# Delta rule: the inverse kept as 64 by 64 blocks in half-width tiles

## What was changed

The first six levels never leave the two 64 by 64 diagonal blocks of a system. These blocks are now kept in tiles of half the width, the upper block on partitions 0 to 63 and the lower on 64 to 127 of the same columns, eight systems to a bank. Each product of a system becomes two products of 64 by 64 by 64 (`blocks`), one per half of the partitions. The block of `A` between the halves is kept apart (`AT_across`), and the last level uses it alone (`across`). The last of the six levels writes its result into the whole `XT`, whose lower left part is cleared and whose upper right part the last level writes. Masks and identity of half width are copied once at the start of the stage. The diff, cut to its core:

```diff
-            t += tiles_of("x0", 4, "act")
+            t += tiles_of("x0", 2, "act")
             for n in range(1, len(LEVELS)):
-                t += [("t1", 4 * n + g, "act") for g in range(4)]
-                for g in range(4):
+                t += [("t1", 2 * n + b, "act") for b in range(2)]
+                for b in range(2):
                     if n < len(LEVELS) - 1:
-                        t += [("u", 4 * n + g, "dve")]
-                    t += [("ut", 4 * n + g, "dve")]
+                        t += [("u", 2 * n + b, "dve")]
+                    t += [("ut", 2 * n + b, "dve")]
...
-        DT, DB, AT, attnT, X, XT = scr(8), scr(9), scr(5), scr(2), scr(6), scr(7)
-        T1, ATl = scr(8), scr(9)
+        DT, DB, attnT, XT_whole = scr(8), scr(9), scr(2), scr(7)
+        DN_SIDE = P // 2
+        DN_IN_SIDE = len(LEVELS) - 1
+        dn_halves = dn_up, dn_down = slice(0, DN_SIDE), slice(DN_SIDE, P)
+
+        def of_side(x):
+            return x.rearrange("p (m n) -> p m n", n=DN_SIDE)
+
+        AT, AT_across, X, XT, T1, ATl = (of_side(scr(b, D, D * n)) for b, n in ((5, 0), (5, 1), (6, 0), (6, 1), (8, 0), (9, 0)))
+        dn_ident = small[:, 384:384 + DN_SIDE]
+        dn_side_level = small[:, 448:448 + DN_IN_SIDE * DN_SIDE // 2].bitcast(BF16).rearrange("p (n c) -> p n c", n=DN_IN_SIDE)
...
+            def blocks(bank, lhsT, rhs, b):
+
+                for c in range(H):
+                    for rows_ in dn_halves:
+                        mm = e.matmul(of_side(bank)[rows_, c, :], lhsT[rows_, H * b + c, :], rhs[rows_, H * b + c, :], start=True, stop=True)
+                mm.then_inc(psum_ready, 1)
+
+            def across(bank, lhsT, rhs, b, from_, to):
+
+                for c in range(H):
+                    mm = e.matmul(of_side(bank)[to, c, :], lhsT[from_, H * b + c, :], rhs[from_, H * b + c, :], start=True, stop=True)
+                mm.then_inc(psum_ready, 1)
+
+            XT_ = m16(XT_whole)
+            for b in range(2):
+                pe.wait_ge(sem("dn_xt"), 2 * b + 2)
+                pe.wait_ge(*bank_free("dn", "x0", b))
+                bank = of_side(bank_of("dn", "x0", b))
+                for c in range(H):
+                    for rows_ in dn_halves:
+                        mm = e.matmul(bank[rows_, c, :], XT[rows_, H * b + c, :], ident[rows_, rows_], start=True, stop=True)
                 mm.then_inc(psum_ready, 1)
             for n in range(1, len(LEVELS)):
-                for g in range(4):
-                    pe.wait_ge(sem("dn_level"), 4 * (n - 1) + g + 1)
+                for b in range(2):
+                    if n < DN_IN_SIDE:
+                        pe.wait_ge(sem("dn_level"), 2 * (n - 1) + b + 1)
                     if n == 1:
-                        pe.wait_ge(*taken("dn", "x0", g))
+                        pe.wait_ge(*taken("dn", "x0", b))
                     else:
-                        pe.wait_ge(*taken("dn", "ut", 4 * (n - 1) + g))
-                    pe.wait_ge(*bank_free("dn", "t1", 4 * n + g))
-                    bank = bank_of("dn", "t1", 4 * n + g)
-                    for c in range(4):
-                        m = 4 * g + c
-                        mm = e.matmul(bank[:, c * P:(c + 1) * P], A_[:, m, :], X_[:, m, :], start=True, stop=True)
-                    mm.then_inc(psum_ready, 1)
-                for g in range(4):
-                    pe.wait_ge(*taken("dn", "t1", 4 * n + g))
-                    if n < len(LEVELS) - 1:
-                        pe.wait_ge(*bank_free("dn", "u", 4 * n + g))
-                        bank = bank_of("dn", "u", 4 * n + g)
-                        for c in range(4):
-                            m = 4 * g + c
-                            mm = e.matmul(bank[:, c * P:(c + 1) * P], XT_[:, m, :], T1_[:, m, :], start=True, stop=True)
-                        mm.then_inc(psum_ready, 1)
-                    pe.wait_ge(*bank_free("dn", "ut", 4 * n + g))
-                    bank = bank_of("dn", "ut", 4 * n + g)
-                    for c in range(4):
-                        m = 4 * g + c
-                        mm = e.matmul(bank[:, c * P:(c + 1) * P], T1_[:, m, :], XT_[:, m, :], start=True, stop=True)
-                    mm.then_inc(psum_ready, 1)
+                        pe.wait_ge(*taken("dn", "ut", 2 * (n - 1) + b))
+                    pe.wait_ge(*bank_free("dn", "t1", 2 * n + b))
+                    bank = bank_of("dn", "t1", 2 * n + b)
+                    if n < DN_IN_SIDE:
+                        blocks(bank, ATl, X, b)
+                    else:
+                        across(bank, AT_across, X, b, dn_up, dn_down)
+                for b in range(2):
+                    pe.wait_ge(*taken("dn", "t1", 2 * n + b))
+                    if n < DN_IN_SIDE:
+                        pe.wait_ge(*bank_free("dn", "u", 2 * n + b))
+                        blocks(bank_of("dn", "u", 2 * n + b), XT, T1, b)
+                    pe.wait_ge(*bank_free("dn", "ut", 2 * n + b))
+                    bank = bank_of("dn", "ut", 2 * n + b)
+                    if n < DN_IN_SIDE:
+                        blocks(bank, T1, XT, b)
+                    else:
+                        across(bank, T1, XT_[:, :, dn_down], b, dn_down, dn_up)
...
             for n in range(1, len(LEVELS)):
-                for g in range(4):
-                    act.wait_ge(psum_ready, job("dn", "t1", 4 * n + g))
-                    bank = bank_of("dn", "t1", 4 * n + g)
+                rows_ = slice(0, P) if n < DN_IN_SIDE else dn_down
+                for b in range(2):
+                    act.wait_ge(psum_ready, job("dn", "t1", 2 * n + b))
                     if n == 1:
-                        act.wait_ge(sem("dn_attn"), g + 1)
-                    a.copy(T1[:, 512 * g:512 * (g + 1)], bank).then_inc(act_took, 1)
+                        act.wait_ge(sem("dn_attn"), b + 1)
+                    a.copy(T1[rows_, H * b:H * (b + 1), :], of_side(bank_of("dn", "t1", 2 * n + b))[rows_, :, :]).then_inc(act_took, 1)
                     act.wait_ge(act_took, act_reads.next())
...
+            for x in dn_halves:
+                v.tensor_copy(dn_side_level[x, :, :], level[x, 0:DN_IN_SIDE, x]).then_inc(dve_step, 1)
+                dve.wait_ge(dve_step, dve_steps.next())
+                v.tensor_copy(dn_ident[x, :], ident[x, x]).then_inc(dve_step, 1)
+                dve.wait_ge(dve_step, dve_steps.next())
...
-                v.tensor_tensor(AT[:, x], bank, DB[:, x], ALU.mult).then_inc(dve_took, 1)
+                these, b16 = slice(4 * i, 4 * i + 4), m16(DB)
+                for dst, rows_, cols_ in ((AT, dn_up, dn_up), (AT, dn_down, dn_down), (AT_across, dn_up, dn_down)):
+                    last = v.tensor_tensor(dst[rows_, these, :], m16(bank)[rows_, :, cols_], b16[rows_, these, cols_], ALU.mult)
+                    if dst is AT:
+                        last.then_inc(dve_step, 1)
+                        dve.wait_ge(dve_step, dve_steps.next())
+                last.then_inc(dve_took, 1)
                 dve.wait_ge(dve_took, dve_reads.next())
 
-                lv = level[:, 0, :].unsqueeze(1).broadcast_to([P, 4, P])
-                idb = ident[:, :].unsqueeze(1).broadcast_to([P, 4, P])
-                a4, x4 = m16(AT)[:, 4 * i:4 * i + 4, :], m16(XT)[:, 4 * i:4 * i + 4, :]
-                v.tensor_tensor(x4, a4, lv, ALU.mult).then_inc(sem("dn_at"), 1)
+                def four_of(mask):
+                    return mask.unsqueeze(1).broadcast_to([P, 4, DN_SIDE])
+                v.tensor_tensor(XT[:, these, :], AT[:, these, :], four_of(dn_side_level[:, 0, :]), ALU.mult).then_inc(sem("dn_at"), 1)
                 dve.wait_ge(sem("dn_at"), done("dn_at"))
-                v.tensor_tensor(x4, idb, x4, ALU.subtract).then_inc(sem("dn_xt"), 1)
+                v.tensor_tensor(XT[:, these, :], four_of(dn_ident), XT[:, these, :], ALU.subtract).then_inc(sem("dn_xt"), 1)
                 dve.wait_ge(sem("dn_xt"), done("dn_xt"))
+
             def level_part(n):
-                for g in range(4):
-                    lv = level[:, n, :].unsqueeze(1).broadcast_to([P, 4, P])
+                for b in range(2):
+                    lv = dn_side_level[:, n, :].unsqueeze(1).broadcast_to([P, H, DN_SIDE])
                     if n >= 2:
-                        dve.wait_ge(psum_ready, job("dn", "t1", 4 * (n - 1) + g))
-                    v.tensor_tensor(m16(ATl)[:, 4 * g:4 * g + 4, :], m16(AT)[:, 4 * g:4 * g + 4, :], lv, ALU.mult).then_inc(sem("dn_level"), 1)
+                        dve.wait_ge(psum_ready, job("dn", "t1", 2 * (n - 1) + b))
+                    x = slice(H * b, H * (b + 1))
+                    v.tensor_tensor(ATl[:, x, :], AT[:, x, :], lv, ALU.mult).then_inc(sem("dn_level"), 1)
                     dve.wait_ge(sem("dn_level"), done("dn_level"))
 
             level_part(1)
@@ -1496,19 +1526,28 @@
                 x = slice(512 * i, 512 * (i + 1))
                 dve.wait_ge(*taken("dn", "qk", i))
```

(72 more changed lines are left out.)

## The program it belongs to

```python
def chunked_gated_delta_rule(q, k, v, g, beta):
    ...
    decay = jnp.exp(jnp.where(causal, gc[..., :, None] - gc[..., None, :], -jnp.inf))
    k_beta = k * beta[..., None]
    a_mat = jnp.where(strict, jnp.einsum('bhnid,bhnjd->bhnij', k_beta, k) * decay, 0.0)
    rhs = jnp.concatenate([v * beta[..., None], k_beta * jnp.exp(gc)[..., None]], axis=-1)
    sol = lax.linalg.triangular_solve(a_mat + jnp.eye(c, dtype=jnp.float32), rhs,
                                      left_side=True, lower=True, unit_diagonal=True)
    u, w = sol[..., :dv], sol[..., dv:]
    ...
    _, o = lax.scan(step, state0, xs)
```

## The kernel as it stood

| what | before |
|---|---|
| time, median of 3 runs (lowest to highest) | 2887.25 us (2885.67 to 2889.5) |
| the profiled execution's own time | 2886.76 us |
| its span | 2885.2 us |
| TensorE matmul busy, share of the span | 2706.9 us, 94% |
| VectorE busy, ScalarE busy | 1523.7 us, 921.5 us |
| mean granted TensorE clock | 0.973 |
| TensorE busy from 160.62 to 171.34 us (one level of the inverse) | 10.72 of 10.72 us |
| VectorE, ScalarE busy in the same stretch | 8.73 us, 5.54 us |
| granted clock from 148.60 to 160.62, from 160.62 to 171.34 us | 0.91, 1.00 |
| DMA share from 148.60 to 182.06 us | 0.00 to 0.01 |

### One profiled run, no edit

The page is one execution under the profiler, slowest core; times in us unless marked ns, Lnnn a source line. Parts: engine busy times, 40 slices in busy tenths (PEclk is TensorE's granted clock), DMA queues, the critical chain, the costliest instruction groups (busy, mean ns, idle before and its releaser), DMA issues.

```text
span 2885.2 us, 40050 instructions
## 1 busy us (share of the span) xinstructions
PE 2706.9 (94%) x16152; PEld 1978.2 (69%) x16152; DVE 1523.7 (53%) x1940; ACT 921.5 (32%) x1035; POOL 254.8 (9%) x294
## 2 busy tenths in 40 slices
PE   8999999999899999998899999999975899999998
PEld 8896444444775444444887888878864788898787
DVE  7876111111773111111777656676599665577755
ACT  4533111110541111110544443454331354353442
POOL 2000000000000000000020000226055000012000
PEclk9999999999999999999999999999987899999999
DMA  9305999999739999999833555355530355542550
GB/s 323 114 1 196 420 421 422 422 422 418 249 115 370 421 422 422 422 422 411 258 100 121 189 189 154 117 178 188 179 98 1 132 177 188 160 146 74 190 190 15
DMA packets 261834, 681.92 MB, mean 236 GB/s; under 512 B 10984, under 2 KB 183280, under 8 KB 211008
## 3 DMA queue, kind: packets, MB, share of 16 engines
q1 hardware_dynamic: 255520, 652.37, 60.5%
q0 software_dynamic: 6176, 27.60, 2.8%
HBM read 678.88 MB, written 1.05 MB: 236 GB/s over the span
## 4 chain that ended last, share of the span: by engine, by line
PE 68%; DVE 15%; SPq 10%; DMA 4%; issue 2%; ACT 2%; DVEq 0%; ACTq 0%
PE psum L649 11%; PE psum L1844 10%; SPq L1794 9%; PE psum L665 7%; PE psum L392 7%; PE psum L376 6%; PE psum L650 6%; PE psum L1869 4%; DMA ring<-moe_w 4%; PE psum L1827 3%; PE psum L315 3%; DVE ring_r L344 2%; PE psum L2449 2%; PE psum L1880 1%; DVE scratch L937 1%
## 5 line engine op out<-in xcount | busy, mean ns | idle before, releaser
L649 PE MATMUL psum<-scratch_r,scratch_r 128*128 128x512 f32 x1408 | 498.3, 398 | 0.1
L650 PE MATMUL psum<-scratch_r,ring_r 128*128 128x256 f32 x1408 | 395.0, 281 | 0.0
L1844 PE MATMUL psum<-ring,scratch 128*64 128x512 f32 x1424 | 317.1, 594 | 14.1 <-DMA ring<-moe_w 13.9
L649 PEld LDWEIGHTS psum<-scratch_r,scratch_r 128*128 128x128 f32 x1408 | 264.4, 188 | 67.5 <-DVE scratch_r L492 2.8
L705 DVE TENSOR_TENSOR ring_r<-ring,scratch_r 128x2048 fp32r<-128x2048 f32 x132 | 295.9, 2294 | 21.9 <-ACT scratch_r L698 21.6
L2043 DVE SCALAR_TENSOR_TENSOR hT_r<-psum,small,hT_r 128x512 fp32r<-128x512 f32 x66 | 46.5, 747 | 453.1 <-ACT hT_r L1982 453.1
L650 PEld LDWEIGHTS psum<-scratch_r,ring_r 128*128 128x128 f32 x1408 | 265.8, 189 | 1.4
L698 ACT CAST scratch_r<-ring 128x2048 fp32r<-128x2048 f32 x132 | 246.9, 1913 | 57.8 <-PE psum L665 57.7
L1844 PEld LDWEIGHTS psum<-ring,scratch 128*64 128x64 f32 x1424 | 101.8, 137 | 209.0 <-issue 206.3
L344 DVE TENSOR_TENSOR ring_r<-ring,scratch_r 128x2048 fp32r<-128x2048 f32 x88 | 208.2, 2375 | 64.5 <-ACT scratch_r L339 62.7
L665 PE MATMUL psum<-scratch_r 128*128 128x512 f32 x704 | 218.9, 392 | 2.4 <-DVE scratch_r L747 2.4
(11 more groups left out here) (544 smaller groups left out, 4156.7 us busy)
## 6 DMA issues: line engine op xcount, KB each, us to landing
ring<-moe_w SPq DMA_DIRECT2D x264, 1024.0 KB, 25.3
scratch<-moe_w SPq DMA_DIRECT2D x120, 1024.0 KB, 25.6
ring<-ffn_w_gate_up SPq DMA_DIRECT2D x88, 1024.0 KB, 5.1
ring<-ffn_w_down SPq DMA_DIRECT2D x44, 1024.0 KB, 4.9
ring<-hgrn_w_in SPq DMA_DIRECT2D x32, 1024.0 KB, 5.7
ring<-a_w_in SPq DMA_DIRECT2D x16, 1024.0 KB, 13.1
ring<-mlstm_w_in SPq DMA_DIRECT2D x12, 1024.0 KB, 5.3
ring<-kv_w SPq DMA_DIRECT2D x8, 1024.0 KB, 12.2
```

The source lines that it names most:

```text
L649: pe.matmul(bank, w[0][:, j, fc], both[:, :, j, :], start=(j == 0), stop=False)
L650: mm = pe.matmul(bank[:, 0:T], w[1][:, j, fc], both[:, 0, j, :], start=False, stop=(j == KT - 1))
L1844: mm = pe.matmul(psum[c, k, :], xg[:, j, c], ws[x][:, i, k, :], start=(j == 0), stop=(j == KT - 1))
```

## Timing with the edit

The edit saved 0.66% of the run time.

| | before | after |
|---|---|---|
| time, median | 2888.38 us (4 runs) | 2869.11 us (4 runs, 2867.63 to 2869.93) |
| ratio, 95% interval | | 0.9934 [0.9917, 0.9951] |
| span of the profiled execution | 2885.2 us | 2868.3 us |
| first product of a level to the transposition of the keys | 148.77 to 211.49, 62.7 us | 152.56 to 192.77, 40.2 us |
| from there to the output projection (L464) | 14.6 us | 16.2 us |

The kernel became faster by 19.3 us, 0.66%. From the first expert product on, everything moved as one piece: 16.97 us earlier there, 16.9 us in the span. So the whole difference between the two profiles lies before it.

A forecast was written before the change was run, and what follows sets the result against it. TensorE was taken to bound the inverse, with VectorE and ScalarE fitting behind: 36 us in place of 63, some 27 less, 1.5 us for copies, so 2887 - 25.5 = 2861.5 us. Predicted 2862 us, 8 times in 10 between 2853 and 2879.

The forecast's parts named there:

- a gain of 25.5 us: Whole kernel: some 27 us less in the inverse, 1.5 us back for new copies, 2887 - 25.5 = 2861.5 us.
- the two diagonal blocks of a system overlap on TensorE: Inverse, block products: the two blocks overlap, so a level costs 5.2 us of TensorE in place of 10.7 us.
- The forecast of 54 ns for a block product: Inverse, TensorE: a block product of 64 columns costs about 54 ns, read from 32 by 32 matmuls of a later stage.
- a middle level at 5.7 us, with VectorE fitting behind TensorE: Inverse, middle levels: 5.2 us of TensorE plus a few copy and subtraction latencies showing, 5.7 us each, three of them.
- the forecast of 36: Whole inverse stretch: 8 + 3 x 5.7 + 11 = 36 us in place of 63.
- the first level, put at 8 us: Inverse, first level: 8 us, since VectorE must also do its masks and a clear.
- the last two, put at 11 us: Inverse, last two levels together: 11 us, with the result written in split copies.
- The chain behind the inverse: After the inverse: no term of its own; the rest was to shift whole.
- The small copies at the start: VectorE, ahead of the gates: new small copies cost 1.5 us.
- That the rest would shift whole: After this mixer: expert loads wait for its end, so the rest shifts whole, giving 2887 - 25.5 = 2861.5 us.
- The way to a slower kernel that was named: Inverse: no overlap or lower clock, level near 10.7 us, added VectorE work shows, near 2890 us; chance of slower 0.06.

## Afterwards

### Why the prediction was right

The forecast was 2862 us, between 2853 and 2879, from a gain of 25.5 us; measured were 2869.11 us, a gain of 19.3 us. Direction and mechanism held, and about a quarter of the gain was missing.

**The main cause: the two diagonal blocks of a system overlap on TensorE.** Products of 64 by 64 at opposite corners of the array, issued in turn, take 29 ns per instruction (0.94 us for 32); a whole product took 0.112 us per instruction with twice the columns. So a level fell from 10.7 to 5.6 us of TensorE (6 banks of 0.94 us, each of 32 instructions). With the same products at the same granted clock of 1.00, but eight upper blocks and then eight lower ones, a bank took 1.51 us and the kernel 2875.08 us, 15.6 us more than in turn (2859.49 us; in both, GpSimd weighed the gate only after the inverse, and products that nobody reads filled three waits of TensorE). In the last level, whose products use one corner at a time, 48 instructions of the same size took 3.01 us at a granted clock of 1.00 (in the run with the gate weighed later), some 60 ns each. The forecast of 54 ns for a block product (two instructions) came out at 58 ns; it had been read from 32 by 32 products of a later stage. The Trainium skill, page "TensorEngine Tiling (Array Packing)", section "Key Properties", states that different tiles can load weights and multiply in parallel; the traces agree, and they show that the order of issue decides how much of it comes. The slower order still gains 11.5 us against 2886.54 us. Its five levels of block products took 45.3 us, where five levels of whole products took 54.6 us before (the first of them partly at the lower clock), and its last level, with half the columns, 6.0 us up to the transposition of the keys in place of 8.2 us. That its blocks still overlap in part (47 ns, against some 60 ns in the last level) was not tested by itself.

**The step that failed: a middle level at 5.7 us, with VectorE fitting behind TensorE.** A middle level is one of the second to the fourth level that has products. The sum looked only at the engines that wait for each other. Before the change GpSimd's weighing of the gate (one instruction over 128 by 2048 elements, 4.5 us) had lain beside subtractions nearly to its end; they read PSUM and ran on at 0.69 us. In the shorter level a mask with both inputs in SBUF fell into it and took 4.34 us. TensorE stood still for 1.8 us, the clock behind it was 0.55 for 3 us, and the three middle levels took 21.8 us, from 158.9 to about 180.7 us (the end of the 192 instructions at 181.65 less the 0.94 us of the last bank), where 17.1 were forecast. With the gate weighed after the inverse the masks took 0.69 us, the inverse 36.1 us in place of 40.2, and the kernel 2863.36 us. That 36.1 us meets the forecast of 36 so closely is partly luck: the first level, put at 8 us, took 6.35 us there, the three middle ones 17.87 us, and the last two, put at 11 us, 11.86 us.

**The chain behind the inverse**, from the transposition of the keys to the output projection, was taken as unchanged. It took 16.2 us in place of 14.6, and it started at a granted clock of 0.50; with the gate weighed later it ran at 1.00 and took 14.6 us. Why the clock was down there and not in that run stays open: the runs show only that the earlier standstill was gone too.

**The work ahead of the products.** The small copies at the start cost 1.0 us (97.60 to 98.63), forecast 1.5. Not forecast were 1.3 us between VectorE's first product on the keys and the first product of a level (10.9 in place of 9.6 us): five operations of 0.43 us per group in place of three of 0.69, and the second of the two transpositions that make `X` at the lower clock, 1.97 us. A further 1.5 us of this profile arose before any changed instruction; in the profiles of four further variants of the changed kernel this shift is between 0.2 and 1.6 us, and its cause is open.

**The sum, by the traces:** -22.5 (inverse) + 1.5 (chain behind) + 1.3 (ahead of the products) + 1.0 (copies) + 1.5 (start) + 0.2 (up to the experts) = -17.0 us at the first expert product. The medians differ by 19.3 us; the two more lie within what runs of the kernel before differ by (2882.7 to 2889.7 us).

**That the rest would shift whole** was right: 16.97 us at the first expert product, 16.9 us in the span.

**The way to a slower kernel that was named** (no overlap, or the lower clock) is real, though not in the order of issue that was built: with one corner at a time and the clock at 0.50 throughout the inverse, the kernel took 2916.31 us, not the 2890 us given, because both came together. The half-empty array did not bring the clock down by itself: with the waits filled it stayed at 1.00 in either order. Only after a standstill, and with one corner at a time, did it stay down.

### What to carry to other kernels

Small products at opposite corners of the array gave their full gain here only when they were issued in turn. Check it by the pace of one bank, since a busy TensorE looks the same at 0.94, 1.51 and 2.68 us per bank. When a stage gets shorter, look at what every engine does beside it at its new time, GpSimd too: an instruction that harmed nobody may fall beside another one that it holds up, and here one more wait moved it to where nothing waits for it.

### What the runs showed of the hardware that was not expected

- A TensorE that is busy without a break can stay at its lower clock. After a standstill of 3.4 us (ahead of the second of the two transpositions that make `X`) the granted clock was 0.50, that is 1.2 GHz, in both orders. In alternating order it was 1.00 again from 153.8 us on. With one corner at a time it stayed 0.50 from 150 to 240 us, with 9.9 to 10.0 of every 10 us busy up to 230 us, and came back between 242 and 245 us, with the whole 128 by 128 products of the next stage. The rows of the changed kernel, and then of the run with one corner at a time:

```profile
150.80 1.97 PE L1182 MATMUL psum<-ident,scratch 64*64 64x64 f32 x32 [3.41 <-DVE scratch L1512]
...
153.30:153.80 0.50, 0.50 (x15) 0.50 (x14) 0.50 (x2) 0.16 (x1) 0.00 (x0) 0.50 0.00 0
153.80:154.30 0.50, 0.50 (x23) 0.50 (x20) 0.50 (x2) 0.00 (x0) 0.00 (x0) 1.00 0.00 0
```

```profile
150.11 1.98 PE L1182 MATMUL psum<-ident,scratch 64*64 64x64 f32 x32 [3.41 <-DVE scratch L1512]
...
242.00:245.00 3.00, 3.00 (x19) 3.00 (x18) 0.96 (x1) 2.31 (x8) 0.00 (x0) 0.59 0.00 0
245.00:248.00 3.00, 3.00 (x28) 2.93 (x27) 0.02 (x1) 2.02 (x4) 0.00 (x0) 1.00 0.02 5
```

- The same order at the same busy share kept 1.00 throughout (150.8 to 200 us) when it was entered without the standstill. Neither the order nor the standstill alone kept the clock down. With both, 957 instructions of the block products took 80.65 us, and without the standstill 45.51 us. The whole kernels took 2916.31 and 2875.08 us, a difference in which weighing the gate later and the fills have a part too.
- A VectorE instruction over 16 elements took 4.53 us beside a GpSimd instruction of 4.51 us, much as the mask of 512 elements had taken 4.34 us. Both ended just behind the GpSimd instruction (0.04 and 0.56 us), so its end, and not their own size, set their time.
